# Padding the 16-token tile of the experts' gather to 128 rows

### What does this kernel compute?

```python
def hier_moe(h, w_grp, b_grp, w_rtr, b_rtr, w1, w3, w2):
    ...
    expert_id = g_sel * EXP_PER_GROUP + e_sel
    combine = jnp.sum(jax.nn.one_hot(expert_id, N_EXPERTS, dtype=F32) * gate[..., None], axis=1)
    hid = jax.nn.silu(jnp.einsum('td,edf->tef', t, w1)) * jnp.einsum('td,edf->tef', t, w3)
    y = jnp.einsum('tef,efd->td', hid * combine[..., None].astype(hid.dtype), w2)
    return y.reshape(bsz, seq, d)
```

### Which lines change?

GpSimd fills the first tile of `rowsH` with zeros at the start of the routing block and ScalarE waits for that before its first copy into `rowsH`. The gather then uses all 128 rows of the first tile, in `rowsH` and in `sel`. A new semaphore `r_padded` is added to the list.

```diff
             @block.gpsimd
             def _(pool):
+                nc.gpsimd.memset(m.rowsH[:, 0, :], 0.0)
+                pool.drain().then_inc(S["r_padded"], 1)
                 for name in MIXING1:
                     pool.sem_clear(S[name])
...
+                act.wait_ge(S["r_padded"], 1)
                 for q in range(4):
                     copy_rows(q)
...
     for d in range(KT):
         o = m.ps[d // 4][:, (d % 4) * P:(d % 4 + 1) * P]
-        for c, (t0, nt) in enumerate(TILES):
-            mm = nc.tensor.matmul(o, m.rowsH[0:nt, c, d * P:(d + 1) * P], m.sel[0:nt, c, :], start=(c == 0), stop=(c == 2))
+        for c in range(3):
+            mm = nc.tensor.matmul(o, m.rowsH[:, c, d * P:(d + 1) * P], m.sel[:, c, :], start=(c == 0), stop=(c == 2))
```

More of the change, by code:

```diff
@@ L1638 @@
 s_idx s_rel s_acc s_logit s_logit_sb s_max s_exp s_den s_prob s_pT s_pT_sb s_pv s_out
-o_mm o_added n1_centred n1_mean n1_squares n1_var n1_rstd n1_scaled n1_done r_logitT r_logitT_sb r_logit r_exp_in r_exp r_masks r_rows r_rows_sb r_counts r_ranks r_nb r_starts r_ended r_spread r_token_row r_table
+o_mm o_added n1_centred n1_mean n1_squares n1_var n1_rstd n1_scaled n1_done r_logitT r_logitT_sb r_logit r_exp_in r_exp r_masks r_rows r_rows_sb r_counts r_ranks r_nb r_starts r_ended r_spread r_token_row r_table r_padded
 e_w1_ahead e_w1_free e_w3_free e_down_free e_w1_in e_w3_in e_down_in
```

### What does the profiler show before the change?

The page is one execution under the profiler, slowest core; times in us unless marked ns, Lnnn a source line. Parts: engine busy times, 40 slices in busy tenths (PEclk is TensorE's granted clock), DMA queues, the critical chain, the costliest instruction groups (busy, mean ns, idle before and its releaser), DMA issues. The chain is left out here.

```text
span 2509.2 us, 33994 instructions
## 1 busy us (share of the span) xinstructions
PE 2279.9 (91%) x12870; PEld 1711.5 (68%) x12870; DVE 835.7 (33%) x1877; ACT 512.9 (20%) x1174; POOL 53.8 (2%) x28
## 2 busy tenths in 40 slices
PE   7989899987999899988698999999999999999998
PEld 6766755544776666544475777788876577787887
DVE  3474243323366223323235332211123533321112
ACT  2222320002313420001422422010012242201000
POOL 0120000000021000000000000000000000000000
PEclk9999989998999998999899999999999999999999
DMA  7220339995222065998643143423345403443333
GB/s 224 79 86 34 154 163 381 424 425 176 104 86 77 1 268 232 425 425 359 203 141 103 46 156 101 169 101 134 140 150 134 143 34 134 122 147 135 134 134 117
DMA packets 165171, 426.67 MB, mean 170 GB/s; under 512 B 40409, under 2 KB 54294, under 8 KB 140454
## 3 DMA queue, kind: packets, MB, share of 16 engines
q1 hardware_dynamic: 165030, 424.80, 45.9%
HBM read 419.06 MB, written 1.05 MB: 167 GB/s over the span
## 5 line engine op out<-in xcount | busy, mean ns | idle before, releaser
L2065 PE MATMUL bank<-hT,W 128*128 128x256 f32 (+1 forms) x1440 | 329.7, 384 | 9.5 <-ACT b_gates L2207 5.9
L2065 PEld LDWEIGHTS bank<-hT,W 128*128 128x128 f32 (+1 forms) x1440 | 268.0, 190 | 57.0 <-issue 16.9
L260 PE MATMUL bank<-hT,W 128*128 128x272 f32 x928 | 239.9, 417 | 16.8 <-issue 11.6
L3057 PE MATMUL bank<-hT,W 128*128 128x256 f32 x1024 | 228.9, 384 | 13.7 <-DVEq L3116 6.7
L3074 PE MATMUL bank<-u_hid,W 128*128 128x256 f32 x1024 | 225.1, 380 | 6.4 <-issue 6.4
L260 PEld LDWEIGHTS bank<-hT,W 128*128 128x128 f32 x928 | 185.9, 203 | 63.0 <-issue 22.1
L3057 PEld LDWEIGHTS bank<-hT,W 128*128 128x128 f32 x1024 | 195.6, 192 | 46.7 <-issue 19.1
L3074 PEld LDWEIGHTS bank<-u_hid,W 128*128 128x128 f32 x1024 | 193.2, 190 | 38.3 <-issue 12.7
L1323 PE MATMUL bank<-e_sel,rowsH 128*128 128x128 f32 (+1 forms) x768 | 148.4, 327 | 5.3 <-issue 4.8
L1323 PEld LDWEIGHTS bank<-e_sel,rowsH 128*128 128x128 f32 (+1 forms) x768 | 113.2, 202 | 43.1 <-issue 17.2
L1437 PE MATMUL bank<-W,e_hs 128*32 128x256 f32 x1792 | 116.4, 418 | 27.0 <-DMA W<-in_w 20.0
(11 more groups left out here) (555 smaller groups left out, 2763.7 us busy)
## 6 DMA issues: line engine op xcount, KB each, us to landing
W<-in_w SPq DMA_DIRECT2D x112, 1024.0 KB, 16.3
W<-in_w_in SPq DMA_DIRECT2D x41, 2048.0 KB, 8.3
e_Wd<-in_w SPq DMA_DIRECT2D x64, 1024.0 KB, 11.9
W<-in_w_up SPq DMA_DIRECT2D x16, 2048.0 KB, 8.4
W<-in_w_down SPq DMA_DIRECT2D x16, 2048.0 KB, 8.0
W<-in_w_out SPq DMA_DIRECT2D x8, 2048.0 KB, 8.1
e_w_ahead<-in_w SPq DMA_DIRECT2D x16, 1024.0 KB, 14.9
W<-in_mem_w_kv SPq DMA_DIRECT2D x6, 2048.0 KB, 10.3
```

The costliest lines, as they stand in the source:

```text
L260: mm = nc.tensor.matmul(bank[:, 0:T], w[:, k, c0:c0 + P], m.hT[:, k, :], **st)
L2065: mm = nc.tensor.matmul(o[0:n, 0:S2], w[:, k, a:a + n], m.hT[:, k, :], start=(k == 0), stop=(k == KT - 1))
L3057: mm = nc.tensor.matmul(ps[j][:, 0:S2], w[:, k, j * P:(j + 1) * P], m.hT[:, k, :], start=(k == 0), stop=(k == KT - 1))
```

### What were the times without the change?

| What | Before |
|---|---|
| median of three runs | 2512.41 us |
| span of the profiled execution | 2509.2 us |
| TensorE matmul busy | 2279.9 us (91%) |
| TensorE weight load busy | 1711.5 us (68%) |
| VectorE / ScalarE / GpSimd busy | 835.7 / 512.9 / 53.8 us |
| mean granted TensorE clock | 0.956 |
| gather products (L1323) busy | 148.4 us, 768 records |

### Faster or slower?

The edit saved 1.2% of the run time.

The changed kernel takes 2483.28 us (median of 4 runs, 2480.46 to 2487.31) against 2512.36 us for the kernel before (median of 4 runs, 2510.04 to 2514.43). The ratio is 0.9884 with a 95% interval of 0.9869 to 0.9899: some 29 us faster. The two profiled spans differ by 25.0 us (2509.2 and 2484.2 us).

The account below looks back on a forecast made before the run. It took DMA of expert weights to bound the later stage, so only earlier transfer starts count: 3.5 - 1.5 + 2.5 = 4.5 us a layer, 9 us in two, 2512.4 - 9 = 2503 us, range 2496 to 2512.

Parts of the forecast that it names:

- a change between 16-row and 128-row products holds the array up: In each gather of 48 products: row changes make it 8.51 us; uniform it would take 6.0 us, 2.5 us less.
- The pace of a uniform gather: On TensorE at full clock: 125 ns a product without row changes, so 48 products take 6.0 us.
- the first gather would stay at a granted clock of 0.52 and save 3.5 us, less 1.5 us for what runs behind it: First gather of each layer: 14.99 us becomes 11.5 us at 0.52; 1.5 us off for products behind at low clock.
- the point where the queue is full: In each expert stage: after the second gather lets the queue fill the 391 to 401 us gap, the queue is full.
- the second gather would save 2.5 us more and fill the queue's gap: Next gather of each layer: saves 2.5 us and lets the queue fill 391 to 401 us, where share is 0.62.
- later gathers only lengthen the waits for weights: Later in the stage, 471 to 566 us, DMA share is 1.01; a faster gather there only lengthens the DMA wait.
- the strongest way to slower: First expert products wholly at half clock, padding gains nothing: some 4 us a layer, 2520 us; slower by over 0.2%: 0.06.
- the memset costs nothing: The memset and its wait lie ahead of the gather, behind TensorE's other work, at no cost.

### Why was the prediction wrong?

The direction was right (2503 us forecast, faster), and the size was not: 29 us came where 9 were forecast, outside the range of 2496 to 2512 us.

The main cause of the 29 us is that TensorE no longer spends the start of each expert stage at half clock among products that change rows, so that the weights of the stage are asked for sooner. From the first gather to the first load of down weights a layer took 48.61 us before and 37.32 us after, 11.3 us less; the stage as a whole became 12.5 us shorter in the first layer and 12.4 us in the second, together the 25 us between the two profiles. What lies behind that load took 175.5 to 178.3 us in both layers of every kernel tried, with gathers of 8.5 us or 5.6 us. So the rest of the stage counts for little, and the padding in the first two gathers of a layer alone gave a gain that can't be told from the whole: ratio 0.9902 (0.9866 to 0.9938), 2484.18 us, against 0.9884 (0.9869 to 0.9899) for all eight gathers.

**That a change between 16-row and 128-row products holds the array up: right.** A gather takes 8.51 us with 16 changes, 7.16 us with 8 and 5.62 us with none, some 0.18 us a change. The Trainium skill says in "TensorEngine Tiling (Array Packing)", section Tiling Modes: "Changing tiling mode (not just tile) drains the TensorE". It does not say that 16 rows among 128 are such a change; if they are, these three times agree with it and put a number to it. The Trainium skill says in "TensorE: Matmul & The Clock Gate", section LDWEIGHTS, that a weight load takes as long for few rows as for 128; the trace agrees, with loads between 181 and 192 ns for both in one gather of the kernel before. So the 16-row products saved nothing in the loading of weights. The pace of a uniform gather was taken as 125 ns a product, 6.0 us; it was 5.62 / 48 = 117 ns, 5.6 us. That error is small.

**That the first gather would stay at a granted clock of 0.52 and save 3.5 us, less 1.5 us for what runs behind it: the step that failed.** The clock was carried over from the profile before as if it belonged to the place in the program. It moved with the products there. With uniform products the clock stayed at 1.00, the first gather took 5.99 us and not 14.84, and the first up products behind it 7.45 us and not 9.91: 8.85 + 2.46 = 11.3 us sooner, where 2.0 us were forecast. With the old 16-row products and the clock held up by four spare products ahead, the gather took 8.7 us; so of the 8.85 us some 6.1 us are clock and 2.7 us the changes of rows. That the forecast still had the right direction is no luck: it looked for the gain ahead of the point where the queue is full, and there it was.

**That the second gather would save 2.5 us more and fill the queue's gap: wrong as a saving, and yet the second gather mattered.** In the changed kernel the clock fell just behind the first up products, the small 16-row products there took 5.36 us and not 3.91, and the second gather 7.25 us and not 8.51; the two nearly cancel, and the down weights were issued 26.1 us after the first load in both kernels. The queue's gap was not filled: counted from the down weights' load, the 10 us of 391 to 401 us before are those of 378.26 to 388.26 us after, and the DMA share is 0.62 in both. But without the padding there the same low clock lasts through the gather. With the padding in the first gather alone, the first load of weights came as early as in the changed kernel (11.18 us), but the second gather took 15.06 us at a clock of 0.50, the DMA share was then 0.00 for 9.4 us, and the ratio to the kernel before was only 0.9951. The second gather's part in the gain is a loss that it prevents.

**That later gathers only lengthen the waits for weights: right.** With the padding in the seven later gathers of a layer alone, some 40 us of gather time went, and the kernel gained 6.3 us (2507.45 against 2513.74 us). In the changed kernel TensorE waited 45.2 us for weights over the span, before 20.0 us, and the DMA share in the later part of the stage is 1.01 in both.

**That the strongest way to slower, a longer low clock and nothing gained from the padding, was unlikely: right.** It did not happen, though the low stretch did move: before it lay between about 346 and 366 us, after between about 361 and 368 us, behind the products that start the loads.

**That the memset costs nothing: right.** It took 0.95 us at 283 us, some 50 us ahead of the copies that wait for it.

One part stays open: why the clock holds in one mixture and falls in another. With the same products, none padded, and half the changes of rows, it held in both layers, and the kernel took 2490.17 us, ratio 0.9902 (0.9878 to 0.9926). With products of 32 rows only and no change of rows at all, it fell to 0.52 in the first gather. So fewer changes can keep it, and their absence is not enough by itself; in this kernel half as many changes gave most of the gain, and the zero rows as such were not needed. What ran just before counts too: in the kernel before the clock fell 0.6 us after the first gather began, behind the small products of the routing, and with four spare products in between it did not fall there. Some 1.2 us a layer (12.5 less 11.3) came later in the stage and were not taken apart.

### What carries over to other kernels?

Products with few rows among products with many were no cheaper here and cost about 0.18 us at each change; pad them, or put them next to each other, which here gave nearly as much with no extra work. A low clock in a profile is not a property of the place: when a change alters the products there, work out the sum at both levels, and for the stretch behind as well. And look for the last piece of work ahead of the moment when the transfers are always under way: here two gathers of eight carried all or nearly all of the gain.

### What did the runs show that was not expected?

Stretches in which TensorE was busy throughout lost the clock all the same. In the first gather of the kernel before it was busy 14.84 of 14.85 us by the profile, at 0.52; in two later gathers of a kernel that uses 32 rows for every product it was 6.70 of 6.70 us at 0.82 and 7.70 of 7.70 us at 0.71. The Trainium skill says in "TensorE: Matmul & The Clock Gate", Part 1, that the clock follows how busy the array has been; the busy column of the profile doesn't show that here.

A low clock also lasted longer where the products under it were held up. In three kernels the clock fell among the small products behind the first up products, in both layers: in the changed one, where the second gather, padded, then took 7.25 and 7.39 us; and with the padding in the first gather alone, or with spare products ahead and no padding, where the second gather, unpadded, took 15.06 us each time. Nor is the place of the fall fixed for the same code: in the first layer of the kernel with the first two gathers padded, the clock fell 2 us ahead of the first gather (0.83 from 342 to 343 us, 0.50 behind), where it held in the changed kernel, and came back within it. That gather took 8.3 us, at a mean clock of 0.70, no second low stretch followed up to 420 us, and the gain stayed.

```profile
344.53:352.90 8.37, 8.35 (x53) 7.93 (x50) 2.62 (x19) 0.00 (x0) 0.00 (x0) 0.70 0.00 0
```
